# Latent attention: rounding and splitting the transposed probabilities of a unit in one pair of instructions instead of two

## The chip, the cores and the metric

The kernel runs on one core of one Trainium2 chip. The metric is the device time of one execution in microseconds (us); the time before is the median of three runs.

## The reference, cut to what matters

An encoder trunk of two layers runs over two independent sequences of 1024 tokens. In each layer one projection feeds four head groups; the change lies in group B, multi-head latent attention with four heads:

```python
def attend(args):
    qn_b, qr_b = args
    sc = (jnp.einsum('bqhd,bkhd->bhqk', qn_b, k_nope)
          + jnp.einsum('bqhr,bkr->bhqk', qr_b, k_rot)).astype(jnp.float32) * scale
    p = jax.nn.softmax(sc, axis=-1).astype(v.dtype)
    return jnp.einsum('bhqk,bkhd->bqhd', p, v)
```

Every query block of 128 tokens sees all 1024 keys, in float32. The kernel gets float32 accuracy from matmuls on rounded operands: a value is split into a rounded part (`hi`) and the rest (`lo = value - hi`), and both are multiplied.

## The kernel before, in words

The kernel is written by hand, one instruction stream per engine with semaphores between them; there is no scheduler, so the order in each stream is the order in which that engine works. It makes four passes (two layers, two sequences). A pass projects the input (L512), runs the convolutions beside that, then the windowed attention (group D), then the latent attention (group B), then the output projection (L778).

The latent attention of a pass has 32 units (NB): four heads of eight query blocks. Two units make a pair w. For unit u the work passes over the engines like this:

- TensorE (PE), `b_scores(u)`, L727: six matmuls of 512 columns give 128 x 1024 scores in PSUM banks 0 and 1 (even u) or 2 and 3 (odd u).
- VectorE (DVE), `b_max(u)`, L1483: the negated maximum of each row.
- ScalarE (ACT), `b_exp(u)`, L1078: the exponential into SBUF tile Pb, with row sums.
- PE, `b_transpose(u)`, L742: eight 128 x 128 transposes into PSUM banks 4 and 5, four in each.
- ACT, `b_hi(u)`, L1086: rounds the transposed probabilities from PSUM into tile PTb.
- DVE, `b_lo(u)`, defined at L1485, recorded at the helper line L1196: PSUM minus the rounded part, into PTb.
- PE, `b_out(w, half)`: per pair, first two transposes that spread the reciprocal row sums (L757), then sixteen matmuls of 256 columns against the values, eight in each half (L762).
- ACT, `b_half(w)`, L1097 and L1098, and DVE, `b_combine(w)`, L1503, L1505 and L1508: the pair's output is copied, summed, normalised and gated.

The streams in the steady loop over i are: PE `b_scores(i)`, `b_transpose(i-1)`, `b_out` of half i-3; ACT `b_hi(i-1)`, `b_exp(i)`, and at odd i `b_half`; DVE `b_max(i)`, at even i `b_recip` (L1495), then `b_lo(i-1)`, and at even i from 6 on `b_combine((i-6)/2)`. Extra work sits at fixed places: at i = 10, 11 and 18, 19 the next head's keys and queries are split on ACT (L1065, L1070) and DVE; at i = 20, 22, 24 and 26 a block of the output weights is split (L897 on ACT, L1196 woR on DVE, after the combine).

Three waits matter here. PSUM banks 4 and 5 exist once: the transposes of unit u may overwrite a bank only when `b_lo(u-1)` has read it, and in the kernel before this is waited for half by half. `b_out` of pair w, first half, waits for the combine of pair w-2, because pairs share two output banks. And the scores of unit u wait until the exponential of unit u-2 has read its banks.

The semaphores bt_mm (transposes done), bpt_hi (rounded) and bpt_lo (split) count two per unit. The round of half 0 starts when the first four transposes are done, while PE does the other four; the split of half 0 starts when half 0 is rounded, while ACT rounds half 1.

Of the kernel before, what the change touches and what calls it, by code (L numbers as in the profile page):

```python
# [25 lines left out]
ACT = mybir.ActivationFunctionType  # L26
# [3 lines left out]
P = 128  # L30
# [5 lines left out]
NT = T // P  # L36
HALF = 512
# [50 lines left out]
NB = HEADS * NT  # L88
# [31 lines left out]
def build(nc, x, w_in, w_out, w_q, w_kv, w_pw, par, g_pre, g_post, rel_bias, onehot, band, rope, y):  # L120
    with ExitStack() as ctx:
# [9 lines left out]
        def at(name, shape, dt, addr):  # L131
            return nc.alloc_sbuf_tensor_at(name, shape, dt, offset=addr)

        def sem(name):
            return ctx.enter_context(nc.semaphore(name))
# [31 lines left out]
        PTb = at("PTb", [P, 2, 2, NT, 256], F32R, r_big + 16 * K)  # L167
        Pb = at("Pb", [P, 2, T], F32, r_big + 48 * K)
# [39 lines left out]
        def sm(name, cols, dt=F32, rows=P):  # L208
            t = at(name, [rows, cols], dt, small[0])
            small[0] += (4 * cols + 31) // 32 * 32  # L210
            assert small[0] <= top[0]
            return t

        ident = sm("ident", P)
# [32 lines left out]
        ps = ctx.enter_context(nc.psum_tensor("ps", [P, 8, 512], F32))  # L247
# [28 lines left out]
        def transpose_x(pe, n, signal):  # L276
            b = 4 + 2 * (n % 2)
            for k in range(KD):
# [17 lines left out]
                 "dpt_hi": 2 * NT, "dpt_lo": 2 * NT, "do_mm": NT, "do_tmp": NT, "do_ok": NT,  # L296
                 "vb_hi": NT, "vb_lo": NT, "qr_ok": 1, "qr_hi": 1, "qr_lo": 1,
                 "k_hi": HEADS, "k_lo": HEADS, "q_hi": HEADS, "q_lo": HEADS, "qrope_ok": HEADS, "up2": 2, "kf2_ok": 1, "qf2_ok": 1,
                 "bs_mm": NB, "bm_ok": NB, "be_ok": NB, "br_ok": NB // 2, "bt_mm": 2 * NB, "bpt_hi": 2 * NB, "bpt_lo": 2 * NB,
                 "bo_mm": NB // 2, "bo_tmp": NB // 2, "bo_ok": NB // 2,  # L300
                 "chi2": NT, "clo2": NT, "o_mm": NT, "osq_ok": NT, "ovar_ok": NT, "ors_ok": NT, "o1_ok": NT, "o2_ok": NT,
                 "free0": 0, "free1": 0}
        q = {n: sem(n) for n in [*TOTAL, "own_dve", "own_pool", "conv_own"]}
# [7 lines left out]
        def got(name, n, ahead=0):  # L311

            return q[name], (now[0] + ahead) * TOTAL[name] + n
# [43 lines left out]
        def pair(c):  # L357
            return ps[:, 2 * (c % 2):2 * (c % 2) + 2, :].rearrange("p b n -> p (b n)")

        def chunk_ps(name):  # L360
            return pair(C[name])
# [11 lines left out]
        with nc.Block() as block:  # L373
# [101 lines left out]
            def _(pe):  # L475
# [11 lines left out]
                for p in range(PASSES):  # L487
                    now[0] = p
                    mm, tr = pe.matmul, pe.transpose
# [43 lines left out]
                    bank45 = ps[:, 4:6, :].rearrange("p b n -> p (b n)")  # L533
# [11 lines left out]
                    for name in CHUNKS:  # L545
                        halves = (1,) if name in CHUNKS[:2] else (0, 1)
                        project(name, halves, range(KD // 2))
                        if name == "bq1":

                            pe.wait_ge(*got("conv_ok", 2))  # L550
                            for h in range(2):
                                for j in range(2):
                                    last = mm(ps[:, 4 + h, :], ones[:, 0:1].broadcast_to([P, P]),
                                              accC[:, j, h * HALF:(h + 1) * HALF], start=(j == 0), stop=(j == 1))
# [18 lines left out]
                    for n in range(NT):  # L573
                        last = tr(chunk_ps("dv_t")[:, n * P:(n + 1) * P], rawD[:, 3, n * P:(n + 1) * P],
                                  ident[:, :])
# [3 lines left out]
                    for m in range(2):  # L579
                        c = C[f"pw{m}"]  # L580
                        wait_pair(c)
                        for j in range(2):
                            for a, b in three:
                                z = (cHi, cLo)[b]
                                for h in range(2):
                                    last = mm(ps[:, 2 * (c % 2) + h, :], wpR[:, a, j, m * P:(m + 1) * P],
                                              z[:, j, h * HALF:(h + 1) * HALF],
                                              start=(j == 0 and (a, b) == (0, 0)),
                                              stop=(j == 1 and (a, b) == (1, 0)))
# [94 lines left out]
                    for c, t0 in (("bv0", 0), ("bv1", NT // 2)):  # L684
                        wait_pair(C[c])
                        for i in range(NT // 2):
                            for a, b in three:
                                last = mm(chunk_ps(c)[:, i * GW:(i + 1) * GW],
                                          kvR[:, a, (t0 + i) * P:(t0 + i + 1) * P], wup[:, b, 2, GW:2 * GW],
                                          start=((a, b) == (0, 0)), stop=((a, b) == (1, 0)))  # L690
# [41 lines left out]
                    def b_transpose(u):  # L732

                        pe.wait_ge(*got("be_ok", u + 1))
                        for half in range(2):
                            if u >= 1:
                                pe.wait_ge(*got("bpt_lo", 2 * u + half - 1))
                            else:
                                pe.wait_ge(*got("kf2_ok", 1))
                            for k in range(NT // 2):  # L740
                                col = half * HALF + k * P
                                last = tr(ps[:, 4 + half, k * P:(k + 1) * P], Pb[:, u % 2, col:col + P], ident[:, :])  # L742
                            last.then_inc(q["bt_mm"], 1)

                    def b_out(w, half):


                        h = 2 * w // NT
                        bank = ps[:, 6 + w % 2, :]
                        if half == 0:  # L750
                            if w >= 2:
                                pe.wait_ge(*got("bo_ok", w - 1))
                            elif w == 0:
                                pe.wait_ge(*got("qf2_ok", 1))
                            pe.wait_ge(*got("br_ok", w + 1))
                            for i in range(2):
                                tr(bank[:, 256 + i * P:256 + (i + 1) * P],  # L757
                                   brc[:, 2 * w + i:2 * w + i + 1].broadcast_to([P, P]), ident[:, :])
                            pe.wait_ge(*got("bpt_lo", 4 * w + 4))
                        for k in range(half * NT // 2, (half + 1) * NT // 2):  # L760
                            for part in range(2):
                                last = mm(bank[:, 0:256], Vb[:, k, h, :, :], PTb[:, w % 2, part, k, :],  # L762
                                          start=(k == 0 and part == 0), stop=(k == NT - 1 and part == 1))
                        if half:
                            last.then_inc(q["bo_mm"], 1)
# [20 lines left out]
                    for i in range(NB + 3):  # L786
                        if i < NB:
                            b_scores(i)
                        if 1 <= i <= NB:
                            b_transpose(i - 1)  # L790
                        if i == NB + 1:
                            out_product(0, (0, 1))
                        if i >= 3:
                            b_out(*divmod(i - 3, 2))
# [53 lines left out]
            def _(act):  # L848
# [20 lines left out]
                for p in range(PASSES):  # L869
                    now[0] = p  # L870
                    bank45 = ps[:, 4:6, :].rearrange("p b n -> p (b n)")
# [200 lines left out]
                    def b_exp(u):  # L1072
                        act.wait_ge(*got("bm_ok", u + 1))
                        if u >= 2:
                            act.wait_ge(*got("bt_mm", 2 * u - 2))
                        elif u == 0:
                            act.wait_ge(*got("qr_lo", 1))
                        act.activation(Pb[:, u % 2, :], pair(u), ACT.Exp, bias=bnb[:, u:u + 1], accum_out=bsm[:, u:u + 1]).then_inc(q["be_ok"], 1)  # L1078

                    def b_hi(u):  # L1080
                        w = u // 2
                        if w >= 2:
                            act.wait_ge(*got("bo_mm", w - 1))
                        for half in range(2):
                            act.wait_ge(*got("bt_mm", 2 * u + half + 1))
                            act.activation(PTb[:, w % 2, 0, half * NT // 2:(half + 1) * NT // 2, u % 2 * P:(u % 2 + 1) * P],  # L1086
                                           ps[:, 4 + half, :].rearrange("p (k t) -> p k t", t=P), ACT.Copy
                                           ).then_inc(q["bpt_hi"], 1)

                    def b_half(w):  # L1090
                        h = 2 * w // NT
# [69 lines left out]
            def _(dve):  # L1161
# [27 lines left out]
                for p in range(PASSES):  # L1189
                    now[0] = p  # L1190
                    tt, ts, stt = dve.tensor_tensor, dve.tensor_scalar, dve.scalar_tensor_tensor
                    bank45 = ps[:, 4:6, :].rearrange("p b n -> p (b n)")

                    def minus(dst, a, hi):

                        return tt(dst, a, hi.bitcast(F32), ALU.subtract)  # L1196
# [287 lines left out]

                    def b_lo(u):  # L1485
                        w = u // 2
                        for half in range(2):
                            dve.wait_ge(*got("bpt_hi", 2 * u + half + 1))
                            dst = PTb[:, w % 2, :, half * NT // 2:(half + 1) * NT // 2, u % 2 * P:(u % 2 + 1) * P]
                            minus(dst[:, 1], ps[:, 4 + half, :].rearrange("p (k t) -> p k t", t=P), dst[:, 0]  # L1490
                                  ).then_inc(q["bpt_lo"], 1)

                    def b_recip(w):
                        dve.wait_ge(*got("be_ok", 2 * w + 2))
# [170 lines left out]
```

## Time and profile before

| | us |
|---|---|
| median of 3 runs (2498.14 to 2498.53) | 2498.44 |
| the profiled execution, its own time | 2496.92 |
| its span, first to last instruction | 2495.1 |

The profile is one execution. PE is busy for 2278.4 us of the span (91%), DVE 1597.5 us (64%), ACT 1016.4 us (41%). The chain of work that ended last lies on PE for 72%, on DVE for 17%, on ACT for 6%. These shares are averages over stages with different limits, so the stage of the change is read by itself: the latent attention of the first pass runs from 423.6 us to about 547 us, and it comes back in each of the four passes. In the timeline a row has the start, the duration of a run of equal instructions, the engine, line and operation, the tiles, the count, and in brackets the idle time before it with what ended it. PEld is the loading of a matmul's weights, which may run ahead of the matmul.

### The profile page before, as it was taken

The numbers are of one execution on the slowest core, as the hardware profiler recorded it, in microseconds if no ns is written. First come the engines' busy times: TensorE is split into PE (matmuls) and PEld (weight loads), VectorE is DVE, ScalarE is ACT, GpSimd is POOL, SyncE is SP. The second block draws the span as 40 slices with busy tenths as digits, with TensorE's granted clock in tenths as the row PEclk, the third lists the DMA queues.
The fourth block names the chain that finished last, engine by engine and source line by source line (L and its number), as shares of the span: only waits on it lengthen the run. The fifth ranks groups of instructions, "written<-read, shape, count | busy, mean of one in ns | idle before, by whom it ended". The sixth has DMA issues, their size and how long they took to land.

```text
span 2495.1 us, 28675 instructions
## 1 busy us (share of the span) xinstructions
PE 2278.4 (91%) x11474; PEld 1896.3 (76%) x11474; DVE 1597.5 (64%) x2127; ACT 1016.4 (41%) x1741; POOL 81.2 (3%) x128
## 2 busy tenths in 40 slices
PE   6999977989999996888999999688899999869888
PEld 5888866778888885677888887567788888767777
DVE  4259487984426948797532794879653288487953
ACT  3211265762321127576332113757532211376741
POOL 1000010000000000000100001000010000100000
PEclk8999989999999998999999999899999999989999
DMA  4211000015211100002421110000332111000022
GB/s 170 68 39 59 30 1 18 1 60 194 93 51 47 51 22 1 17 9 78 178 91 51 47 43 22 18 1 18 128 135 85 51 47 47 9 18 1 26 76 85
DMA packets 38804, 136.31 MB, mean 55 GB/s; under 512 B 4720, under 2 KB 5232, under 8 KB 38672
## 3 DMA queue, kind: packets, MB, share of 16 engines
q1 hardware_dynamic: 38672, 134.47, 15.9%
q8 instruction: 92, 1.51, 0.3%
q14 instruction: 40, 0.33, 0.0%
HBM read 116.63 MB, written 17.83 MB: 54 GB/s over the span
## 4 chain that ended last, share of the span: by engine, by line
PE 72%; DVE 17%; ACT 6%; issue 3%; DMA 1%; SPq 0%; POOL 0%; POOLq 0%; ACTq 0%
PE ps L512 44%; PE ps L778 13%; PE ps L727 3%; DVE bnb L1483 2%; DVE PTb L1196 2%; PE ps L762 2%; PE ps L742 2%; DVE woR L1196 1%; PE ps L522 1%; ACT Pd L1016 1%; PE ps L647 1%; PE ps L279 1%; DVE PTd L1196 1%; PE ps L656 1%; PE ps L624 1%
## 5 line engine op out<-in xcount | busy, mean ns | idle before, releaser
L512 PE MATMUL ps<-hT,stat 128*128 128x512 f32 x4416 | 1010.0, 390 | 0.0
L512 PEld LDWEIGHTS ps<-hT,stat 128*128 128x128 f32 x4416 | 827.5, 188 | 173.3 <-issue 1.9
L778 PE MATMUL ps<-woR,catR 128*128 128x512 f32 x1536 | 365.7, 399 | 22.0 <-DVE catR L1196 13.3
L778 PEld LDWEIGHTS ps<-woR,catR 128*128 128x128 f32 x1536 | 292.8, 192 | 86.8 <-DVE catR L1196 14.1
L1263 DVE SCALAR_TENSOR_TENSOR accC<-uC,parT,accC 128x1024 f32<-128x1024 f32 x240 | 290.3, 1278 | 0.0
L1196 DVE TENSOR_TENSOR stat<-raw,stat 128x1024 fp32r<-128x1024 f32 x92 | 112.3, 1221 | 133.7 <-ACT stat L897 133.3
L897 ACT ACTIVATE stat<-raw 128x1024 fp32r<-128x1024 f32 x92 | 97.0, 1054 | 215.6 <-PE ps L512 215.3
L1483 DVE TENSOR_REDUCE bnb<-ps 128x1 f32<-128x1024 f32 x128 | 156.1, 1220 | 35.6 <-PE ps L727 34.7
L903 ACT ACTIVATE th<-ps 128x1024 f32<-128x1024 f32 x40 | 41.1, 1028 | 334.5 <-PE ps L512 334.5
L1196 DVE TENSOR_TENSOR PTb<-ps,PTb 128x512 fp32r<-128x512 f32 x256 | 163.7, 680 | 19.9 <-ACT PTb L1086 19.4
L742 PE MATMUL ps<-ident,Pb 128*128 128x128 f32 x1024 | 135.9, 275 | 42.8 <-ACT Pb L1078 42.3
L1078 ACT ACTIVATE Pb<-ps,bnb 128x1024 f32<-128x1024 f32 x128 | 142.9, 1117 | 74.1 <-DVE bnb L1483 73.5
L742 PEld LDWEIGHTS ps<-ident,Pb 128*128 128x128 f32 x1024 | 115.4, 140 | 75.8 <-ACT Pb L1078 66.2
L1086 ACT ACTIVATE PTb<-ps 128x512 fp32r<-128x512 f32 x256 | 138.9, 595 | 54.4 <-PE ps L742 52.4
L762 PE MATMUL ps<-PTb,Vb 128*128 128x256 f32 x1024 | 152.9, 293 | 0.0
L762 PEld LDWEIGHTS ps<-PTb,Vb 128*128 128x128 f32 x1024 | 130.5, 191 | 0.0
L1150 ACT ACTIVATE junk<-ps 128x1024 f32<-128x1024 f32 x32 | 32.9, 1028 | 234.6 <-PE ps L778 234.6
L624 PE MATMUL ps<-ident,Pd 128*128 128x128 f32 x352 | 59.4, 309 | 73.1 <-ACT Pd L1016 72.5
L727 PE MATMUL ps<-Ke,Qe 96*128 96x512 f32 x384 | 109.7, 427 | 14.9 <-DVE Qo L1196 14.9
L1218 DVE SCALAR_TENSOR_TENSOR cat<-th,ps 128x1024 f32<-128x1024 f32 x24 | 29.3, 1221 | 139.5 <-ACT th L903 139.4
L624 PEld LDWEIGHTS ps<-ident,Pd 128*128 128x128 f32 x352 | 44.0, 157 | 90.2 <-ACT Pd L1016 89.8
L1560 DVE TENSOR_SCALAR oss<-oss 128x1 f32<-128x1 f32 x32 | 4.9, 154 | 163.5 <-ACT junk L1150 142.2
(189 smaller groups left out, 2699.6 us busy)
## 6 DMA issues: line engine op xcount, KB each, us to landing
raw<-w_in SPq DMA_DIRECT2D x100, 512.0 KB, 3.5
raw<-w_out SPq DMA_DIRECT2D x32, 512.0 KB, 3.5
y<-xs SPq DMA_DIRECT2D x32, 512.0 KB, 2.6
xs<-x SPq DMA_DIRECT2D x16, 512.0 KB, 3.5
xs<-y SPq DMA_DIRECT2D x16, 512.0 KB, 3.5
xd<-x SPq DMA_DIRECT2D x8, 512.0 KB, 10.4
ropeT<-rope SPq DMA_DIRECT2D x4, 1024.0 KB, 5.9
xd<-y SPq DMA_DIRECT2D x8, 512.0 KB, 10.9
```

The lines of the kernel that those rows point to most:

```text
L512: last = mm(ps[:, 2 * (c % 2) + h, :], w[:, a, k, :], hT[:, h, b, k, :], start=(k == 0 and (a, b) == (0, 0)), stop=(k == KD - 1 and (a, b) ...
L624: last = tr(bank45[:, (2 * b + g) * P:(2 * b + g + 1) * P], Pd[:, u % 2, g, b * P:(b + 1) * P], ident[:, :])
L727: last = mm(ps[:, 2 * (u % 2) + half, :], Q[0:rows, a, i * P:(i + 1) * P], Kk[0:rows, b, half * HALF:(half + 1) * HALF], start=((a, b) == ...
L742: last = tr(ps[:, 4 + half, k * P:(k + 1) * P], Pb[:, u % 2, col:col + P], ident[:, :])
L762: last = mm(bank[:, 0:256], Vb[:, k, h, :, :], PTb[:, w % 2, part, k, :], start=(k == 0 and part == 0), stop=(k == NT - 1 and part == 1))
L778: last = mm(ps[:, 2 * (n % 2) + h, :], catR[:, n % 2, a, k, :], woR[k][:, b, h * HALF:(h + 1) * HALF], start=(k == 0 and (a, b) == (0, 0)) ...
L897: act.activation(dst, src, ACT.Copy).then_inc(q["whi"], 1)
L1078: act.activation(Pb[:, u % 2, :], pair(u), ACT.Exp, bias=bnb[:, u:u + 1], accum_out=bsm[:, u:u + 1]).then_inc(q["be_ok"], 1)
L1086: act.activation(PTb[:, w % 2, 0, half * NT // 2:(half + 1) * NT // 2, u % 2 * P:(u % 2 + 1) * P], ps[:, 4 + half, :].rearrange("p (k t) - ...
L1196: return tt(dst, a, hi.bitcast(F32), ALU.subtract)
L1263: conv.add(stt(accC[:, j, :], uC[:, j, int(t):int(t) + T], w, accC[:, j, :], ALU.mult, ALU.add))
L1483: dve.tensor_reduce(bnb[:, u:u + 1], pair(u), AX.X, ALU.max, negate=True).then_inc(q["bm_ok"], 1)
```

## The change

The eight transposes of a unit become one block with one wait before it and one signal after it. The rounding is one ACT instruction over 1024 columns (both banks), the split one DVE instruction over 1024 columns. The three semaphores count once per unit, and the waits on them elsewhere are rewritten to the same events.

```diff
-                 "bs_mm": NB, "bm_ok": NB, "be_ok": NB, "br_ok": NB // 2, "bt_mm": 2 * NB, "bpt_hi": 2 * NB, "bpt_lo": 2 * NB,
+                 "bs_mm": NB, "bm_ok": NB, "be_ok": NB, "br_ok": NB // 2, "bt_mm": NB, "bpt_hi": NB, "bpt_lo": NB,
                     def b_transpose(u):
                         pe.wait_ge(*got("be_ok", u + 1))
-                        for half in range(2):
-                            if u >= 1:
-                                pe.wait_ge(*got("bpt_lo", 2 * u + half - 1))
-                            else:
-                                pe.wait_ge(*got("kf2_ok", 1))
-                            for k in range(NT // 2):
-                                col = half * HALF + k * P
-                                last = tr(ps[:, 4 + half, k * P:(k + 1) * P], Pb[:, u % 2, col:col + P], ident[:, :])
-                            last.then_inc(q["bt_mm"], 1)
+                        if u >= 1:
+                            pe.wait_ge(*got("bpt_lo", u))
+                        else:
+                            pe.wait_ge(*got("kf2_ok", 1))
+                        for k in range(NT):
+                            last = tr(ps[:, 4 + k // 4, k % 4 * P:(k % 4 + 1) * P], Pb[:, u % 2, k * P:(k + 1) * P], ident[:, :])
+                        last.then_inc(q["bt_mm"], 1)
                     def b_out(w, half):
-                            pe.wait_ge(*got("bpt_lo", 4 * w + 4))
+                            pe.wait_ge(*got("bpt_lo", 2 * w + 2))
                     def b_exp(u):
-                            act.wait_ge(*got("bt_mm", 2 * u - 2))
+                            act.wait_ge(*got("bt_mm", u - 1))
                     def b_hi(u):
-                        for half in range(2):
-                            act.wait_ge(*got("bt_mm", 2 * u + half + 1))
-                            act.activation(PTb[:, w % 2, 0, half * NT // 2:(half + 1) * NT // 2, u % 2 * P:(u % 2 + 1) * P],
-                                           ps[:, 4 + half, :].rearrange("p (k t) -> p k t", t=P), ACT.Copy
-                                           ).then_inc(q["bpt_hi"], 1)
+                        act.wait_ge(*got("bt_mm", u + 1))
+                        act.activation(PTb[:, w % 2, 0, :, u % 2 * P:(u % 2 + 1) * P],
+                                       bank45.rearrange("p (k t) -> p k t", t=P), ACT.Copy).then_inc(q["bpt_hi"], 1)
                     def b_lo(u):
-                        for half in range(2):
-                            dve.wait_ge(*got("bpt_hi", 2 * u + half + 1))
-                            dst = PTb[:, w % 2, :, half * NT // 2:(half + 1) * NT // 2, u % 2 * P:(u % 2 + 1) * P]
-                            minus(dst[:, 1], ps[:, 4 + half, :].rearrange("p (k t) -> p k t", t=P), dst[:, 0]
-                                  ).then_inc(q["bpt_lo"], 1)
+                        dve.wait_ge(*got("bpt_hi", u + 1))
+                        dst = PTb[:, w % 2, :, :, u % 2 * P:(u % 2 + 1) * P]
+                        minus(dst[:, 1], bank45.rearrange("p (k t) -> p k t", t=P), dst[:, 0]).then_inc(q["bpt_lo"], 1)
```

## Rows read from the trace of the kernel before

**Rows 1.** Busy time by stretch: core: us, busy (count) per engine, granted clock, DMA share, GB/s

```profile
423.60:547.00 123.40, 110.78 (x718) 95.07 (x718) 108.23 (x164) 91.21 (x167) 0.00 (x0) 0.98 0.10 31
...
495.00:500.00 5.00, 2.78 (x19) 2.19 (x18) 4.87 (x6) 2.64 (x6) 0.00 (x0) 1.00 0.00 0
...
550.00:555.00 5.00, 5.00 (x15) 3.86 (x14) 1.41 (x4) 0.00 (x0) 0.00 (x0) 0.51 0.00 0
```

**Rows 2.** Groups by line and shape: count | busy us, mean ns | idle before, releaser

```profile
L1196 DVE TENSOR_TENSOR PTb<-ps,PTb 128x512 fp32r<-128x512 f32 x256 | 163.7, 680 | 19.9 <-ACT PTb L1086 19.4
...
L1086 ACT ACTIVATE PTb<-ps 128x512 fp32r<-128x512 f32 x256 | 138.9, 595 | 54.4 <-PE ps L742 52.4
...
L1169 DVE TENSOR_TENSOR hT<-ps,hT 128x1024 fp32r<-128x1024 f32 x32 | 38.3, 1219 | 20.0 <-ACT hT L852 20.0
```

**Rows 3.** The chain that ended last, in order of time, 445 to 452 us

```profile
445.23 0.88 PE ps L742 x8
...
449.33 0.22 PE ps L757 x2
...
450.51 1.39 PE ps L727 x6
451.90 0.87 PE ps L742 x8
```

**Rows 4.** Timeline, the first two units of the first pass

```profile
429.05 1.09 PE L742 MATMUL ps<-ident,Pb 128*128 128x128 f32 x8 [0.15 <-ACT Pb L1078]
429.75 1.08 ACT L1086 ACTIVATE PTb<-ps 128x512 fp32r<-128x512 f32 x2 [0.74 <-PE ps L742]
...
430.72 1.12 ACT L1078 ACTIVATE Pb<-ps,bnb 128x1024 f32<-128x1024 f32 x1
...
431.98 1.09 PE L742 MATMUL ps<-ident,Pb 128*128 128x128 f32 x8 [0.43 <-ACT Pb L1078]
```

**Rows 5.** Timeline of DVE in the steady part, split and combine

```profile
446.48 1.27 DVE L1196 TENSOR_TENSOR PTb<-ps,PTb 128x512 fp32r<-128x512 f32 x2
447.67 0.41 DVE L1503 TENSOR_TENSOR tmpB<-ps,tmpB 64x256 f32<-64x256 f32 x1
...
448.56 0.42 DVE L1508 SCALAR_TENSOR_TENSOR cat<-tmpB,cat 64x256 f32<-64x256 f32 x1
```

**Rows 6.** Timeline, a pair's output held up by the combine

```profile
472.42 0.43 PE L757 MATMUL ps<-ident,brc 128*128 128x128 f32 x2 [0.16 <-DVE cat L1508]
```

**Rows 7.** Timeline, one pair in which output weights are split

```profile
522.80 1.09 PE L742 MATMUL ps<-ident,Pb 128*128 128x128 f32 x8 [0.70 <-ACT Pb L1078]
...
523.55 1.09 ACT L1086 ACTIVATE PTb<-ps 128x512 fp32r<-128x512 f32 x2
...
524.18 1.29 DVE L1196 TENSOR_TENSOR PTb<-ps,PTb 128x512 fp32r<-128x512 f32 x2 [0.28 <-ACT PTb L1086]
...
527.86 1.22 DVE L1483 TENSOR_REDUCE bnb<-ps 128x1 f32<-128x1024 f32 x1
...
529.11 1.11 ACT L1078 ACTIVATE Pb<-ps,bnb 128x1024 f32<-128x1024 f32 x1 [1.25 <-DVE bnb L1483]
...
530.37 1.09 PE L742 MATMUL ps<-ident,Pb 128*128 128x128 f32 x8 [0.70 <-ACT Pb L1078]
```

**Rows 8.** Timeline, input blocks transposed, rounded and split 1024 columns at a time

```profile
43.63 1.91 PE L279 MATMUL ps<-ident,xr 128*128 128x128 f32 x16
44.71 1.94 ACT L852 ACTIVATE hT<-ps 128x1024 fp32r<-128x1024 f32 x2 [2.54 <-PE ps L279]
45.77 2.36 DVE L1169 TENSOR_TENSOR hT<-ps,hT 128x1024 fp32r<-128x1024 f32 x2 [2.14 <-ACT hT L852]
...
48.18 10.79 PEld L512 LDWEIGHTS ps<-hT,statE 128*128 128x128 f32 x48 [0.29 <-DVE hT L1169]
```

**Rows 9.** Timeline, a unit at a change of heads

```profile
488.49 1.04 PE L742 MATMUL ps<-ident,Pb 128*128 128x128 f32 x8
...
490.22 1.09 ACT L1086 ACTIVATE PTb<-ps 128x512 fp32r<-128x512 f32 x2
```

## Prediction

> **What bounds the kernel now.** I read the shares of the whole span only to leave them: the change touches one stage. So first the busy time by stretch of the latent attention [rows 1]: in 123.40 us PE is busy 110.78 us and DVE 108.23 us, two engines near their limit, and the granted clock is 0.98, full speed. Then the groups by line [rows 2]: 256 rounds of 512 columns on ACT and 256 splits on DVE; they become 128 of each. Then the chain of work that ended last [rows 3]: in the steady part it never leaves PE. From the transposes at 445.23 us to those two units later at 451.90 us is 6.67 us for a pair, without a gap. Last the timeline, for the hand-offs between the engines [rows 4 to 9]: they decide, because what PE waits for is a loop through ACT and DVE that now is only a little shorter than 6.67 us.
>
> **The loops before.** T stands for the start of a unit's transposes. From T to its round is 429.05 to 429.75, 0.70 us [rows 4]: the round starts after four transposes, while the other four run. From the round to the split is 523.55 to 524.18, 0.63 us [rows 7]: after one half. From the split to the next DVE instruction 446.48 to 447.67, 1.19 us; the combine runs from 447.67 to 448.56 + 0.42 = 448.98, 1.31 us [rows 5]. PE can wait for exactly that combine: at 472.42 us the spread of a pair's output stood until the combine's last operation [rows 6]; such a hand-off takes 0.05 us (the split of 45.77 + 2.36 = 48.13, PE at 48.18 [rows 8]). Spread and output take 449.33 to 450.51, 1.18 us, the scores 1.39 us, and then come the transposes [rows 3]. So a loop of two units goes transposes, round, split, combine, output, scores, transposes: 0.70 + 0.63 + 1.19 + 1.31 + 0.05 + 1.18 + 1.39 = 6.45 us, 0.22 us under PE's 6.67: hidden. Where output weights are split, DVE's other loop binds: 522.80 to 530.37, 7.57 us, is 0.75 to the round, 0.63 to the split, 3.68 from the split over combine and weight split to the maximum at 527.86, 1.25 to the exponential, 1.26 to the transposes [rows 7]. PE idles there.
>
> **The change, step by step.**
> 1. The round waits for all eight transposes. Eight take 0.88 us on PE [rows 3], so half of that, 0.44, comes on top of 0.70: at most 1.14. The same form, eight transposes rounded at once, shows 43.63 to 44.71, 1.08 us [rows 8]. I take 1.10, so +0.40; bounds 1.08 and 1.14.
> 2. The split waits for the whole round: 44.71 to 45.77, 1.06 us in that same form [rows 8], in place of 0.63: +0.43.
> 3. One split of 1024 columns takes 1.219 us [rows 2]; two in a row end 2.36 us after the first starts [rows 8], so the next instruction follows 2.36 - 1.22 = 1.14 us after the start, in place of 1.19: -0.05.
> 4. On ACT one round in place of two: the exponential follows its first round after 429.75 to 430.72, 0.97 us [rows 4]; two 1024-column rounds end after 1.94 us [rows 8], so one takes 0.97 at most. I take -0.02; bounds 0 and -0.05.
> 5. The transposes wait for the whole split before them, not for its first half. The loop of one unit becomes 1.10 + 1.06 + 1.22 + 0.05 = 3.43 us, where PE needs 6.67 / 2 = 3.34. The loop through the exponential is 431.98 - 429.05 = 2.93 us before [rows 4], 2.93 + 0.40 - 0.02 = 3.31 after, which stays under it. Queued behind the waiting transposes on PE are an output half and the next scores.
> 6. Fewer semaphore counts cost nothing that I could price; no DMA, no buffer and no queue of SP or POOL changes.
>
> Row and rule come apart at step 3. The rows price the DVE instruction saved at 0.05 us. The Trainium skill's page "Perfetto Trace Analysis", section "Optimizing Scalar/DVE Operations", says that grouping into larger operations raises throughput if the engine is saturated, and puts the cost per instruction at about 125 ns for DVE and 51 ns for ScalarE on PSUM; by it 128 x 0.176 = 22.5 us of busy time go, an estimate from that page. The same section says the opposite for engines that are not saturated but hold up others: breaking instructions up may let work finish sooner. This kernel before has it so broken up.
>
> **The sum for one pass (32 units).** The two-unit loop is 1.10 + 1.06 + 1.14 + 1.31 + 0.05 + 1.18 + 1.39 = 7.23 us and binds in place of 6.67.
> - The first two steps, from unit 0 to 2: 2.93 to 3.43 each, +1.0. The next three, no combine yet: 3.34 to 3.43 each, +0.3.
> - Six plain pairs with a combine (units 5 to 9, 13 to 17, 27 to 31): 7.23 - 6.67 = +0.56 each, +3.4.
> - Three pairs with a weight split: 1.10 + 1.06 + 3.63 + 1.25 + 1.26 = 8.30 in place of 7.57, +0.73 each, +2.2.
> - Two pairs at a change of heads: there the round starts 1.73 us after the transposes anyway, behind a key split on ACT (488.49 to 490.22 [rows 9]), so step 1 is covered by that split, and what remains is 0.43 - 0.05 = 0.38 each, +0.8. The two pairs after them have their head's splits on DVE before the probabilities' split; bounds 0 and 0.73 each, I take 0, as DVE is late there by its own work.
> - The last unit: its split comes later by 0.40 + 0.43, less the 0.07 by which one split (1.22) is shorter than the two (1.29 [rows 7]), +0.75, and with it the start of the output projection.
>
> Together 1.0 + 0.3 + 3.4 + 2.2 + 0.8 + 0.75 = 8.45 us, four passes 33.8 us. The profiled execution took 2496.92 us, 1.8 outside its span, so 2530.7; the median of the runs stands 1.5 us above it, so 2532 us. A measurement of this kernel tells 0.2%, 5 us, from no change.
>
> **The rivals.**
> - *Only the one-unit loop binds.* Against it stands the two-unit loop's length, for it that the loop's output step needs the combine just in time. Then the six plain pairs cost 2 x 3.43 - 6.67 = 0.19 in place of 0.56, 2.2 us less in a pass: 2523 us.
> - *The clock falls too.* Idle PE time grows, and right after the stage's end, where PE had idled, the granted clock is 0.51 [rows 1], near the lower level of 1.2 GHz. Against it: with PE busy 2.78 of 5 us inside the stage it stays 1.00 [rows 1], and the plain pairs will idle far less. If it fell for 5 us twice a pass, each fall would cost 2.5 us of work, 20 us in all: 2552 us.
> - *Nothing shows.* If the round did not really start on half the transposes, or what PE has queued ahead covered both delays, PE's 6.67 would stay: 2498 us. Against it: 0.70 us lies before the eight transposes' end at 1.09 [rows 4], and the slack is 0.22 against +0.78.
> - *Faster, DVE's busy time decides.* DVE is busy 88% of the stage [rows 1]. If its throughput and not the hand-offs set the pace, each unit gains step 3's 0.05 us: 128 x 0.05 = 6.4 us, 2492 us. The point from which it decides: the two-unit loop must stay shorter than DVE's own work in a pair; by the rows it is 7.23 against 6.67. The Trainium skill's grouping rule ("Perfetto Trace Analysis", "Optimizing Scalar/DVE Operations") points this way; the trace has 88%, not saturation.
>
> **How the numbers follow.** The forecast (both loops bind) has 0.72, the one-unit loop alone 0.10, the clock 0.08, nothing 0.06, faster 0.04. Slower by over 0.2% is 0.72 + 0.10 + 0.08 = 0.90, within 0.06, faster 0.04. The range takes in the second case with the tail and the head pairs at their low ends (2523 - 5 = 2518) and, at the top, step 1 at 1.14 and no gain on DVE, +0.09 a pair over nine pairs and four passes (3 us), and both late head pairs at 0.73 (6 us): 2532 + 9, and some of the clock, 2544. It leaves out the last two cases and the clock in full, 0.18.
>
> **What would show it.** In the profile after: 128 rounds of about 1.02 us on ACT and 128 splits of 1.22 us; the round about 1.10 us after the transposes' start (0.70 would break step 1); the split 1.06 after the round; transposes that wait for the split of the unit before, or spreads that wait for the combine, in plain pairs; plain pairs of 7.2 us and weight pairs of 8.3; the stage some 8 us longer in each pass at a clock of 0.98, and PE's busy time unchanged. Pairs still at 6.67 us would make it wrong, as would a stage that grows where no hand-off changed.

## The result, and the profile after

The changed kernel takes 2538.6 us (median of four runs, 2537.26 to 2541.21) against 2498.3 us before: a ratio of 1.0163, 95% interval 1.0146 to 1.0181, or 40.3 us slower. The forecast was 2532 us, 33.8 us slower.

The page of the changed kernel: busy time, the chain by engine, and three groups of section 5. Lines moved: the split is now L1192, the round L1083, the transposes L740.

```profile
span 2536.5 us, 28419 instructions
...
PE 2298.8 (91%) x11474; PEld 1897.8 (75%) x11474; DVE 1592.7 (63%) x1999; ACT 1009.0 (40%) x1613; POOL 81.0 (3%) x128
...
PE 69%; DVE 18%; ACT 7%; issue 4%; DMA 1%; SPq 0%; POOL 0%; ACTq 0%; POOLq 0%
...
L1192 DVE TENSOR_TENSOR PTb<-ps,PTb 128x1024 fp32r<-128x1024 f32 x128 | 156.3, 1221 | 75.2 <-ACT PTb L1083 74.4
...
L740 PE MATMUL ps<-ident,Pb 128*128 128x128 f32 x1024 | 136.4, 276 | 57.4 <-DVE PTb L1192 36.6
...
L1083 ACT ACTIVATE PTb<-ps 128x1024 fp32r<-128x1024 f32 x128 | 131.3, 1025 | 113.0 <-PE ps L740 112.9
```

Both instructions that were made larger cost less than the pairs they replace: splits 156.3 us against 163.7, rounds 131.3 against 138.9 [rows 2]. The price stands in the idle time, the last column: DVE now waits 75.2 us for the round where it waited 19.9; ACT waits 113.0 us for the transposes where it waited 54.4; and PE has a new releaser, the split.

The chain of the changed kernel that ended last, a plain pair, in order of time (start, us, what):

```profile
447.50 1.06 PE ps L740 x8
...
448.64 1.03 ACT PTb L1083
...
449.70 1.23 DVE PTb L1192
450.92 0.33 DVE tmpB L1497
...
451.28 0.43 DVE tmpB L1499
451.73 0.43 DVE cat L1502
...
452.20 0.43 PE ps L755 x2
452.63 0.95 PE ps L760 x8
453.59 1.40 PE ps L727 x6
454.98 0.89 PE ps L740 x8
```

Before, this chain did not leave PE in this stretch [rows 3]. Now it is the two-unit loop link by link: transposes, round, split, the three operations of the combine, spread, output, scores, transposes. The next plain pair runs from 451.07 to 458.38 on its transposes, 7.31 us; before it was 6.67.

The timeline, first units of the changed kernel (the loop of one unit) and then a weight pair:

```profile
429.44 1.09 PE L740 MATMUL ps<-ident,Pb 128*128 128x128 f32 x8 [0.29 <-ACT Pb L1076]
...
430.57 1.02 ACT L1083 ACTIVATE PTb<-ps 128x1024 fp32r<-128x1024 f32 x1 [1.19 <-PE ps L740]
...
431.63 1.23 DVE L1192 TENSOR_TENSOR PTb<-ps,PTb 128x1024 fp32r<-128x1024 f32 x1 [1.22 <-ACT PTb L1083]
...
433.00 1.06 PE L740 MATMUL ps<-ident,Pb 128*128 128x128 f32 x8 [1.09 <-DVE PTb L1192]
...
531.43 1.09 PE L740 MATMUL ps<-ident,Pb 128*128 128x128 f32 x8 [0.74 <-ACT Pb L1076]
...
539.69 1.09 PE L740 MATMUL ps<-ident,Pb 128*128 128x128 f32 x8 [0.74 <-ACT Pb L1076]
```

The round starts 1.13 us after the transposes (before 0.70 [rows 4]), the split 1.06 after the round (before 0.63 [rows 7]), the next transposes 3.56 us after the first (before 2.93). A weight pair is 8.26 us, 7.57 before.

From the first unit's transposes to the last unit's, a pass takes 124.8 us in place of 114.6 (125.1 in the first pass), four times 10.2 us: the stage holds all of the loss. From there to the next pass's first transposes it is 499.8 us on average before and after.

### The profile page after: what moved, and what is told of

It is laid out like the page before. It is cut to its first block, busy times and chain, and to the rows that moved or that the text cites. A ratio compares the mean times of both kernels' runs of the same rounds, so it can differ in the third digit from the quotient of the medians.

```text
span 2536.5 us, 28419 instructions
## 1 busy us (share of the span) xinstructions
PE 2298.8 (91%) x11474; PEld 1897.8 (75%) x11474; DVE 1592.7 (63%) x1999; ACT 1009.0 (40%) x1613; POOL 81.0 (3%) x128
## 4 chain that ended last, share of the span: by engine, by line
PE 69%; DVE 18%; ACT 7%; issue 4%; DMA 1%; SPq 0%; POOL 0%; ACTq 0%; POOLq 0%
PE ps L512 43%; PE ps L776 13%; DVE PTb L1192 4%; PE ps L740 3%; ACT PTb L1083 2%; DVE bnb L1479 2%; PE ps L727 2%; PE ps L760 1%; PE ps L647 1%; DVE woR L1192 1%; PE ps L522 1%; PE ps L279 1%; DVE PTd L1192 1%; ACT Pd L1014 1%; PE ps L656 1%
## 5 line engine op out<-in xcount | busy, mean ns | idle before, releaser
L1192 DVE TENSOR_TENSOR PTb<-ps,PTb 128x1024 fp32r<-128x1024 f32 x128 | 156.3, 1221 | 75.2 <-ACT PTb L1083 74.4
L1192 DVE TENSOR_TENSOR stat<-raw,stat 128x1024 fp32r<-128x1024 f32 x92 | 112.4, 1222 | 133.7 <-ACT stat L895 133.3
L740 PE MATMUL ps<-ident,Pb 128*128 128x128 f32 x1024 | 136.4, 276 | 57.4 <-DVE PTb L1192 36.6
L740 PEld LDWEIGHTS ps<-ident,Pb 128*128 128x128 f32 x1024 | 111.5, 141 | 102.0 <-ACT Pb L1076 98.7
L1083 ACT ACTIVATE PTb<-ps 128x1024 fp32r<-128x1024 f32 x128 | 131.3, 1025 | 113.0 <-PE ps L740 112.9
## 6 DMA issues: line engine op xcount, KB each, us to landing
xd<-x SPq DMA_DIRECT2D x8, 512.0 KB, 10.2
```

The lines of the kernel that those rows point to most:

```text
L740: last = tr(ps[:, 4 + k // 4, k % 4 * P:(k % 4 + 1) * P], Pb[:, u % 2, k * P:(k + 1) * P], ident[:, :])
L1083: act.activation(PTb[:, w % 2, 0, :, u % 2 * P:(u % 2 + 1) * P], bank45.rearrange("p (k t) -> p k t", t=P), ACT.Copy).then_inc(q["bpt_hi"], 1)
```

## The experiments

All ratios are against the kernel before, run on the same chip.

**1 to 3. Which of the two instructions, and which wait.** The change joins three things: the round waits for eight transposes, the split waits for a whole round, the transposes wait for a whole split.

Experiment 1, the round in halves again, in the changed kernel (the transposes again signal after each four, not shown):

```diff
-                        act.wait_ge(*got("bt_mm", u + 1))
-                        act.activation(PTb[:, w % 2, 0, :, u % 2 * P:(u % 2 + 1) * P],
-                                       bank45.rearrange("p (k t) -> p k t", t=P), ACT.Copy).then_inc(q["bpt_hi"], 1)
+                        for half in range(2):
+                            act.wait_ge(*got("bt_mm", 2 * u + half + 1))
+                            act.activation(PTb[:, w % 2, 0, half * NT // 2:(half + 1) * NT // 2, u % 2 * P:(u % 2 + 1) * P],
+                                           ps[:, 4 + half, :].rearrange("p (k t) -> p k t", t=P), ACT.Copy
+                                           ).then_inc(q["bpt_hi"], 1)
...
-                        dve.wait_ge(*got("bpt_hi", u + 1))
+                        dve.wait_ge(*got("bpt_hi", 2 * u + 2))
```

> The changed kernel with the round on ACT in two halves again (the first starts after four transposes); the split stays one instruction and the transposes wait for all of it. Loop theory (the time is the length of the loops transposes, round, split, back): the second half's round ends 1.78 us after the transposes' start (it starts at about 1.19 behind the first), so the split starts at 1.81 in place of 2.16; one-unit loop 1.81 + 1.22 + 0.14 = 3.17 us, under PE's 3.34; two-unit loop 1.81 + 1.14 + 1.31 + 0.05 + 1.18 + 1.39 = 6.88 us against 6.67; weight pairs 7.95. Sum about +4 us a pass, about 2515 us. Rival A (only the wait of the transposes for the whole split costs): about the changed kernel's time, 2538 us. Rival B (only the 1024-column round on ACT costs): near 2498 us.

Measured: 2517.2 us, ratio 1.0077 (1.0062 to 1.0092). The timeline of a plain pair in this kernel:

```profile
445.75 1.04 PE L740 MATMUL ps<-ident,Pb 128*128 128x128 f32 x8
446.44 1.09 ACT L1085 ACTIVATE PTb<-ps 128x512 fp32r<-128x512 f32 x2 [0.45 <-PE ps L740]
...
447.56 1.22 DVE L1195 TENSOR_TENSOR PTb<-ps,PTb 128x1024 fp32r<-128x1024 f32 x1 [0.32 <-ACT PTb L1085]
...
452.68 1.04 PE L740 MATMUL ps<-ident,Pb 128*128 128x128 f32 x8
```

The round starts 0.69 us after the transposes, the split at 1.81, and the pair takes 6.93 us (6.88 expected). Weight pairs take 7.88 us (7.95 expected). Half the loss is gone.

Experiment 2, the split in halves again, the round whole (an edit of the kernel before; the lines that make the round one instruction are those of the change and are not shown again):

```diff
-                            last.then_inc(q["bt_mm"], 1)
+                        last.then_inc(q["bt_mm"], 1)
...
-                            dve.wait_ge(*got("bpt_hi", 2 * u + half + 1))
+                            dve.wait_ge(*got("bpt_hi", u + 1))
```

> The changed kernel with the split on DVE in two halves again and the transposes waiting half by half; the transposes signal once and the round is one instruction of 1024 columns. Loop theory: the one-unit loop falls to about 2.9 us and no longer binds, but the two-unit loop keeps its length (1.12 + 1.06 + 1.19 + 1.31 + 0.05 + 1.18 + 1.39 = 7.30 us), weight pairs stay at 8.3; only the first steps of a pass shrink, from 3.55 to 3.31 us. About +9 us a pass: 2530 to 2536 us. Rival A (only the transposes' wait for the whole split costs): near 2498 us. Rival B (only the 1024-column round costs): 2538 us, as changed.

Measured: 2538.2 us, ratio 1.0161 (1.0146 to 1.0177), the changed kernel's time to a microsecond. Its timeline, a plain pair and the spread that waits for the combine in it:

```profile
451.66 1.09 PE L742 MATMUL ps<-ident,Pb 128*128 128x128 f32 x8
...
453.11 0.43 PE L757 MATMUL ps<-ident,brc 128*128 128x128 f32 x2 [0.36 <-DVE cat L1506]
...
459.02 1.09 PE L742 MATMUL ps<-ident,Pb 128*128 128x128 f32 x8
```

The plain pair takes 7.36 us, against 7.31 in the changed kernel. The time is 2 us above the expected range and on rival B's number. The loop of one unit did get shorter (3.30 us between the first units' transposes, 3.56 in the changed kernel) and still the plain pairs gained nothing. What PE waits for in them is the combine: the loop of two units holds them by itself. A split in halves saves nothing there as long as it starts when a whole round is done, and its second instruction puts 0.05 us back into the loop.

Experiment 3, the kernel before, with the transposes waiting for both halves of the split:

```diff
-                                pe.wait_ge(*got("bpt_lo", 2 * u + half - 1))
+                                pe.wait_ge(*got("bpt_lo", 2 * u))
```

> The kernel before with one edit: the transposes of a unit wait for both halves of the split before them, not half by half; rounds and splits stay in halves. Loop theory: one-unit loop 0.70 + 0.63 + 0.60 + 0.68 + 0.14 = 2.75 us, under PE's 3.34, two-unit loop untouched: 2498 us, within 5 us. Rival A (that wait is what costs): 2520 to 2540 us.

Measured: 2496.5 us, ratio 0.9995 (0.9985 to 1.0004). That wait alone costs nothing; rival A is out. Rival B, the round's form alone, is out too: with the round in halves the whole split still costs 19 us. The time goes with the delay of the first split: 1.33 us after the transposes before (1.41 in a plain pair, behind DVE's own maximum), 1.81 in experiment 1, 2.2 in experiment 2 and in the changed kernel, at 0, 19, 40 and 40 us.

**4. The order on DVE.**

```diff
+                        if i >= 6 and i % 2 == 0:
+                            b_combine((i - 6) // 2)
+                        if 1 <= i <= NB:
                             b_lo(i - 1)
-                        if i >= 6 and i % 2 == 0:
-                            b_combine((i - 6) // 2)
```

> The changed kernel with the order of DVE turned at even steps: the combine of an older pair runs before the split, while DVE waits for the round, in place of after it. No work is added or taken away. Loop theory: the combine leaves the two-unit loop; the one-unit loop of 3.53 us binds, 7.06 a pair in place of 7.32; in weight pairs the loop loses 1.31 us and DVE's own work of about 7.2 us binds in place of 8.26. About 4.5 us a pass less than the changed kernel: about 2518 us. Rival C (not the two-unit loop but only the one-unit loop, or the clock, costs in plain pairs): plain pairs stay at 7.3 us, only the weight pairs gain, 2525 us or more.

Measured: 2512.4 us, ratio 1.0069 (1.0042 to 1.0096). Near the number, but not for the reason. The timeline of this kernel:

```profile
448.79 1.07 PE L740 MATMUL ps<-ident,Pb 128*128 128x128 f32 x8
448.85 1.23 DVE L1479 TENSOR_REDUCE bnb<-ps 128x1 f32<-128x1024 f32 x1 [0.21 <-PE ps L727]
...
450.07 0.40 DVE L1497 TENSOR_TENSOR tmpB<-ps,tmpB 64x256 f32<-64x256 f32 x1
...
451.29 1.21 DVE L1192 TENSOR_TENSOR PTb<-ps,PTb 128x1024 fp32r<-128x1024 f32 x1
...
452.65 1.06 PE L740 MATMUL ps<-ident,Pb 128*128 128x128 f32 x8 [0.46 <-DVE PTb L1192]
...
557.77 3.06 PE L776 MATMUL ps<-woR,catR 128*128 128x512 f32 x12 [2.61 <-DVE catR L1192]
```

The maximum of the next unit comes first on DVE, so the combine does not fit into the wait for the round: the split starts 2.50 us after the transposes, not 2.2, and most plain pairs get longer, 7.45 us ahead of the first change of heads and 7.72 behind it. As a test of the two-unit loop this run is void, as it puts another loop in its place. The gain came elsewhere: from pairs at a change of heads (8.6 and 9.2 us in place of 9.8 and 10.5) and most of all from the stage's end, where 4.1 us a pass went (last row; the changed kernel's is shown below).

**5 and 6. The loop through the combine, tested by its length.** The product with the spread reciprocals is left out of the combine, so the output is not normalised, in the changed kernel and, as a control, in the kernel before:

```diff
-                        own.add(tt(t, t, rbB[rows, w % 2, :], ALU.mult))
-                        own.wait()
                         y_ = cat[rows, 2 + h // 2, i * P:(i + 2) * P]
```

> The changed kernel without the middle operation of the combine (the product with the spread reciprocals, 0.45 us of DVE per pair), so the latent attention's output is left without its normalisation; everything else stays. Loop theory: the combine is a link of the two-unit loop that binds in plain pairs, so they fall from 7.32 until the one-unit loop holds them, 2 x 3.53 = 7.06 us; weight pairs 8.26 to 7.81; the pairs at a change of heads 0.4 less each. About 3.7 us a pass: about 2524 us. Rival (in plain pairs the one-unit loop or the clock binds, not the loop through the combine): plain pairs stay at 7.3 us; only weight and head pairs gain, 2529 us or more.

> Control: the kernel before without the same operation of the combine. Loop theory: plain pairs stay at PE's own 6.67 us, as the loop through the combine was 0.22 us under it; weight pairs, bound by DVE, go from 7.57 to about 7.13, head pairs 0.4 less: about 2.5 us a pass, 2488 us. If plain pairs fell too, the loop would have bound them before already, and the slack of the forecast would be wrong.

Measured: 2516.4 us, ratio 1.0075 (1.0060 to 1.0091), in the changed kernel; 2471.5 us, ratio 0.9898 (0.9884 to 0.9911), in the one before. Timelines, transposes two units apart, first of the changed kernel with the shorter combine, then of the control:

```profile
451.78 1.06 PE L740 MATMUL ps<-ident,Pb 128*128 128x128 f32 x8 [0.18 <-DVE PTb L1192]
...
458.96 1.06 PE L740 MATMUL ps<-ident,Pb 128*128 128x128 f32 x8 [0.20 <-DVE PTb L1192]
```

```profile
450.61 1.04 PE L742 MATMUL ps<-ident,Pb 128*128 128x128 f32 x8
...
457.27 1.04 PE L742 MATMUL ps<-ident,Pb 128*128 128x128 f32 x8
...
525.50 1.07 ACT L897 ACTIVATE woR<-raw 128x1024 fp32r<-128x1024 f32 x1
...
526.60 1.23 DVE L1196 TENSOR_TENSOR woR<-raw,woR 128x1024 fp32r<-128x1024 f32 x1 [0.47 <-ACT woR L897]
```

Plain pairs fall from 7.31 to 7.18 us in the changed kernel (those after a change of heads from 7.48 to 7.18), where the releaser is the split, so the one-unit loop now holds them at 3.59 a unit; in the kernel before they stay at 6.64 to 6.72, all but the last (6.60 to 6.16). So in the changed kernel the combine is a link of what holds plain pairs, and the two-unit loop stands only 0.13 us a pair above the one-unit loop, 0.30 behind a change of heads. In plain pairs either loop alone would have cost most of the loss: experiment 2 shows the two-unit loop by itself, experiment 5 the one-unit loop.

The totals missed, as the sums left out the rest of the stage. The control came out 16.5 us under its 2488: the pairs at and behind a change of heads and the last pair lost 2.7 us a pass, and the stage's end gave 4.1, where twelve matmuls took 3.02 us in place of 5.49 at a higher granted clock. The change costs 44.9 us with the shorter combine, 40.3 with the full one, so it is the pairs and not the totals that test the loop.

The control also corrected me: its weight pairs stay at 7.57 us. There the weight split on DVE waits for the weight's round on ACT. The rows of the kernel before:

```profile
525.61 1.07 ACT L897 ACTIVATE woR<-raw 128x1024 fp32r<-128x1024 f32 x1
...
526.28 0.42 DVE L1508 SCALAR_TENSOR_TENSOR cat<-tmpB,cat 64x256 f32<-64x256 f32 x1
526.72 1.23 DVE L1196 TENSOR_TENSOR woR<-raw,woR 128x1024 fp32r<-128x1024 f32 x1
```

That round ended at 525.61 + 1.07 = 526.68 and the combine at 526.28 + 0.42 = 526.70, with the split at 526.72: two loops of one length, and my sum had seen one.

**7 to 10. A better kernel.** The turned order of experiment 4 in the kernel before:

> The kernel before with the order of DVE turned at even steps: the combine of the older pair runs before the split. With the changed kernel this order shortened the pairs at a change of heads by 1.1 to 1.4 us and the idle time of PE before the output projection by 1.5 us, but lengthened plain pairs by 0.1. Expected with halves kept: plain pairs about 6.7 (DVE starts the split 2.4 us after the transposes, its first half is ready 0.73 later, 3.2 us, under 3.34), head pairs 1 us shorter, weight pairs between 7.2 and 7.57, the stage's end 1 to 2 us earlier: about 4 us a pass, 2482 us. Rival (the late split stalls the transposes in plain pairs): plain pairs 7.0 or more, 2498 us or slower.

Measured: 2489.8 us, ratio 0.9970 (0.9958 to 0.9981). The rival's 7.0 us in plain pairs came true (7.30 behind the first change of heads), and with it a stage 1.0 us longer in each pass. Yet the time fell: the stage's end gave 4.3 us a pass.

The weight splits moved to odd steps:

```diff
-W_OUT_AT = {NB * 5 // 8 + 2 * k: k for k in range(EARLY)}
+W_OUT_AT = {NB * 5 // 8 + 2 * k + 1: k for k in range(EARLY)}
```

> The kernel before with the four splits of output weights moved from even steps of the loop (where the combine is) to the odd steps behind them (one number in a table). Loop theory: the DVE loop of 7.57 us loses the weight split (1.14 us), and DVE's own work of about 7.2 us a pair binds: 7.2 to 7.3 in place of 7.57, three or four pairs a pass, about 1 us a pass: 2494 us. Rival (DVE's own work and not the loop binds the weight pairs now): 2498 us.

Measured: 2521.0 us, ratio 1.0091 (1.0078 to 1.0105): a miss, and outside the rival too. The timeline of this kernel:

```profile
526.88 1.03 PE L742 MATMUL ps<-ident,Pb 128*128 128x128 f32 x8
...
527.29 1.05 ACT L897 ACTIVATE woR<-raw 128x1024 fp32r<-128x1024 f32 x1
...
528.24 1.06 ACT L1086 ACTIVATE PTb<-ps 128x512 fp32r<-128x512 f32 x2
528.37 1.23 DVE L1196 TENSOR_TENSOR woR<-raw,woR 128x1024 fp32r<-128x1024 f32 x1 [1.82 <-ACT woR L897]
...
530.72 1.27 DVE L1196 TENSOR_TENSOR PTb<-ps,PTb 128x512 fp32r<-128x512 f32 x2
```

At odd steps ACT copies a pair's output first, so the weight's round runs where the probabilities' round is due, which starts 1.36 us after the transposes; and on DVE the weight split and the next maximum run ahead of the split, which starts 3.84 us after the transposes. Four pairs average 9.0 us where three took 7.57 and one 6.72: the same injury as the change itself, a late first split.

The combine ahead of the split at the last step only, then there and at the two changes of heads (the edit of the second is shown; the first has the last step alone):

```diff
+                            if (i in HEAD_AT and i % 2 == 0 or i == NB):
+                                b_combine((i - 6) // 2)
                             b_lo(i - 1)
-                        if i >= 6 and i % 2 == 0:
+                        if i >= 6 and i % 2 == 0 and not (i in HEAD_AT and i % 2 == 0 or i == NB):
                             b_combine((i - 6) // 2)
```

> The kernel before with the combine ahead of the split at one step only, the last one with a split (i = 32), behind which the output projection waits. Everywhere in the steady part the order stays. If the gain of the turned order everywhere (2489.8 us) came from the stage's end, where PE then idled 2.58 us in place of 3.32 and the clock stayed at 1.00 (twelve matmuls in 3.0 us in place of 5.5), the whole of it must be here and the loss of the plain pairs (7.02 against 6.67 us) gone: 4.3 us a pass, about 2481 us. Rival (the gain came from the pairs at a change of heads): 2495 us or more.

> The same, and the combine ahead of the split also at the two steps with a change of heads (i = 10 and 18), where the turned order gave 0.5 and 0.8 us a pass: about 2476 us. If the next plain pair gives these back, no better than the run before it.

Measured: 2495.7 us, ratio 0.9990 (0.9982 to 0.9999), at the last step alone, far from 2481 and on the rival's number; and 2485.5 us, ratio 0.9950 (0.9937 to 0.9964), with the heads. The second beats the kernel before and the changed one, though it missed its 2476. Of the 10.2 us between the two, the pairs at the heads (8.84 and 9.24 us in place of 9.32 and 10.07) account for 5; the rest was not traced to a pair, but the granted clock of the stage is 1.00 in all four passes of the second and 0.96 to 1.00 in those of the first. What went wrong with the first stands in the timelines of PE at the stage's end, after the last probabilities: kernel before, experiment 7, experiment 9.

```profile
549.06 5.49 PE L778 MATMUL ps<-woR,catR 128*128 128x512 f32 x12 [3.32 <-DVE catR L1196]
```

```profile
551.13 3.01 PE L778 MATMUL ps<-woR,catR 128*128 128x512 f32 x12 [2.58 <-DVE catR L1196]
```

```profile
549.52 4.36 PE L778 MATMUL ps<-woR,catR 128*128 128x512 f32 x12 [2.58 <-DVE catR L1196]
```

The idle time shrank as expected, 3.32 to 2.58 us. But the same twelve matmuls took 5.49, 3.01 and 4.36 us, by the granted clock behind the idle time, 0.50, 1.00 and 0.67. With equal idle time the clock held in all four passes of experiment 7 and fell in three of four in experiment 9; in the one where it held (3.00 us), it had been lower inside the stage, 0.96, and the stage 1.9 us longer.

## Why the prediction was right

- **Steps 1 and 2 (round waits for eight transposes, split for a whole round)** hold to a few hundredths: +0.43 against +0.40, 1.06 against 1.06. Experiment 2, which has these two waits and the split still in halves, has the whole cost; experiment 1, without the first, has half. Step 3 holds: 1.14 us from the split's start to the combine's (449.70 to 450.84).
- **Step 5** was short. I took 0.05 us from a split's end to PE; at the transposes it is 0.14 (431.63 + 1.23 = 432.86 to 433.00). The 0.05 was read at a weight load [rows 8]; the weight load of these transposes starts 0.11 after the split. The one-unit loop is 3.53 to 3.59 us, not 3.43. The first five steps of a pass cost 2.0 us, not 1.3; one of them carries a rotary copy on DVE (3.82 us), hidden before.
- **The two-unit loop** was named with all its links, at 7.23 us. Measured: 7.31 to 7.49. Plain pairs cost 4.3 us a pass where I had 3.4. Experiments 2, 5 and 6 show the loop, and that with the one-unit loop at 3.59 us the two are nearly of one length: the 0.37 us a pair that the prediction put between them is 0.13 to 0.30.
- **Weight pairs**: 8.26 against 8.30 (one of twelve took 8.54), +0.69 against +0.73. The size held; that DVE's loop alone binds them before did not, as the control showed.
- **Pairs at a change of heads**: 0.94 a pass against 0.8. The pairs after them I took at 0: the second gave 0.24 us back, the first cost 1.03. There the clock fell, in all four passes, as one rival had it, though smaller. The timeline of PE in the changed kernel, its busy time by stretch, and the same place in the kernel before:

```profile
471.90 1.09 PE L740 MATMUL ps<-ident,Pb 128*128 128x128 f32 x8 [2.11 <-ACT Pb L1076]
...
474.35 2.52 PE L727 MATMUL ps<-Ko,Qo 128*128 128x512 f32 x6
```

```profile
470.00:475.00 5.00, 3.10 (x18) 3.01 (x19) 4.93 (x6) 3.87 (x6) 0.00 (x0) 0.80 0.00 0
```

```profile
467.71 1.09 PE L742 MATMUL ps<-ident,Pb 128*128 128x128 f32 x8 [2.10 <-ACT Pb L1078]
```

  Six score matmuls take 2.52 us, in plain pairs 1.55, at a granted clock of 0.80 in that stretch. Before, the same 2.10 us of waiting left the clock at 1.00. In experiment 1 this pair took 8.29 us in the first pass, where the clock fell, and 7.20 in the other three, where it held: the fall costs 1.1 us a pass, an estimated 4 of the 40 us. In three of the four passes it fell a second time, ahead of the first weight split, but there the two units took 8.86 us in each pass, with the fall and without.
- **The last unit**: the output projection starts 6.12 us after the last transposes in place of 5.36, the 0.75 forecast. It did not reach the end: the twelve matmuls behind it ran faster, 4.53 us in the first pass and 5.25 to 5.28 in the others, 5.49 before. In the first pass that is more than the delay; in the others some 0.4 us of it is left behind them, and goes before the next pass in places that were not traced. The row of the changed kernel:

```profile
560.63 4.53 PE L776 MATMUL ps<-woR,catR 128*128 128x512 f32 x12 [4.11 <-DVE catR L1192]
```

- **PE's busy time** was to stay and rose by 20.4 us (2278.4 to 2298.8), a sign that I had wrong. It rose inside the stage, from 103.4 us in most passes to 108.5 to 109.7. In the two passes of experiment 1 in which the clock held through the stage it is 105.3, so the lower clock is in it, but the rise was not taken apart further. The stage's clock, 0.97 to 0.99, is the one foretold.
- **The rivals.** Only the one-unit loop: it would have cost most of the loss in plain pairs too, at its measured length; experiment 2 rules it out as the only one. Nothing shows: out, at 40 us. Faster by DVE's busy time: DVE did lose 4.8 us of it, and the time rose by 40. The two groups lost 7.4 and 7.6 us, 15.0 in all, and that saving did not decide. The prediction's estimate by the cost per instruction in the Trainium skill ("Perfetto Trace Analysis", "Optimizing Scalar/DVE Operations") was 22.5. The other half of that section of the Trainium skill, that breaking instructions up may let work finish sooner where ScalarE and VectorE are not saturated but hold up others, agrees with experiments 1 to 3: with both in halves, the split alone whole and both whole the price goes 0, 19, 40 us.

In sum a pass lost 10.2 us where I had 8.45: 0.7 from the first steps, 0.9 from plain pairs, 0.9 more for the pairs at heads and behind them, less some 0.1 at the weight pairs and 0.75 that the stage's end gave back. The path that was forecast is the one that was found. The sum came this near in part by luck: two terms that were left out or too small, the clock and the hand-off, have on the other side the late output projection, which did not show.

## What to carry to other kernels

Price a merged instruction by the loops it is a link of, not by its own time: write down each loop that comes back to the same buffer, with its length, and compare it with the bounding engine's work over the same number of units. Here an estimated 0.22 us of slack in two units met 0.8 us of lost overlap. Halves matter where the consumer can start on the first one; a half at the end of the loop, behind a whole one, buys nothing.

## What was not expected

- A hand-off from DVE to PE that took 0.05 us in one place, to a weight load, took 0.14 at the transposes, 0.11 to their weight load.
- Two loops of equal length can hide one another (526.68 and 526.70 us in the kernel before): shortening one of them, in the control, moved nothing.
- The granted clock behind an idle stretch of PE was not settled by the length of that stretch. In one execution of experiment 3, the same 3.31 us of idle were followed by the same twelve matmuls in 3.0 us in two passes and in 5.49 in the other two, at a granted clock of 1.00 and of 0.50. A row of each, first and second pass:

```profile
548.87 3.01 PE L778 MATMUL ps<-woR,catR 128*128 128x512 f32 x12 [3.31 <-DVE catR L1196]
...
1162.68 5.49 PE L778 MATMUL ps<-woR,catR 128*128 128x512 f32 x12 [3.31 <-DVE catR L1196]
```

  What decides it stays open; no run isolates it. It is worth up to 2.5 us a pass, so what these experiments gained at the stage's end does not come from the order on DVE alone.
